# Loading the inputs of four stages from inside the stage ahead of them, in borrowed SBUF

**Trace summary.** How to read it: one execution, slowest core, us unless ns; L and a number is a source line. 1 busy time by engine, 2 the same in 40 slices (tenths; PEclk the granted TensorE clock), 3 DMA queues, 4 the chain that set the end, 5 groups by cost and what they waited for, 6 DMA issues and landing times. The chain is left out here.

```text
span 4354.7 us, 58485 instructions
## 1 busy us (share of the span) xinstructions
PE 3847.0 (88%) x21510; PEld 3156.3 (72%) x21510; DVE 2217.2 (51%) x4664; ACT 1848.4 (42%) x3120; POOL 197.1 (5%) x267
## 2 busy tenths in 40 slices
PE   6999988999867888887685688899999999999988
PEld 6899986777644554554353477798988989889886
DVE  5322227777666766683286333452543525335264
ACT  4111116666556776764442322242433424334243
POOL 0000000000111110100100001100000000000000
PEclk9999999999979999998897899999999999999999
DMA  4335445533132221201796746544443444444354
GB/s 135 111 125 157 125 127 125 103 82 87 37 67 63 45 45 24 43 14 21 196 355 185 216 149 224 184 126 164 141 168 128 146 164 146 164 134 160 132 175 144
DMA packets 556546, 558.98 MB, mean 128 GB/s; under 512 B 225921, under 2 KB 457361, under 8 KB 551997
## 3 DMA queue, kind: packets, MB, share of 16 engines
q1 hardware_dynamic: 539666, 500.61, 38.9%
q0 software_dynamic: 16592, 54.55, 4.0%
HBM read 444.70 MB, written 110.36 MB: 127 GB/s over the span
## 5 line engine op out<-in xcount | busy, mean ns | idle before, releaser
L2537 DVE TENSOR_TENSOR w_lo<-w_raw,w_hi 128x2048 fp32r<-128x2048 f32 x191 | 437.8, 2292 | 629.9 <-ACT w_hi L2503 613.6
L2503 ACT CAST w_hi<-w_raw 128x2048 fp32r<-128x2048 f32 x191 | 364.4, 1908 | 550.7 <-PE ps_y L2488 541.5
L2467 PE MATMUL ps_u<-h_hi,w_hi 128*128 128x384 f32 (+1 forms) x1536 | 505.0, 329 | 32.6 <-DVE w_lo L2537 21.3
L2468 PE MATMUL ps_u<-h_lo,w_hi 128*128 128x384 f32 (+1 forms) x1536 | 502.4, 327 | 0.0
L2469 PE MATMUL ps_u<-h_hi,w_lo 128*128 128x384 f32 (+1 forms) x1536 | 502.2, 327 | 0.0
L2486 PE MATMUL ps_y<-w_hi,hid_hi 128*128 128x512 f32 x1088 | 423.5, 389 | 0.5 <-DVE w_lo L2537 0.4
L2487 PE MATMUL ps_y<-w_lo,hid_hi 128*128 128x512 f32 x1088 | 423.4, 389 | 0.0
L2488 PE MATMUL ps_y<-w_hi,hid_lo 128*128 128x512 f32 x1088 | 423.3, 389 | 0.0
L353 PE MATMUL ps_u<-hT_hi,wi_hi 128*128 128x436 f32 (+1 forms) x920 | 339.5, 369 | 17.3 <-DVE hT_lo L482 14.2
L355 PE MATMUL ps_u<-hT_hi,wi_lo 128*128 128x436 f32 (+1 forms) x920 | 334.2, 363 | 0.0
L354 PE MATMUL ps_u<-hT_lo,wi_hi 128*128 128x436 f32 (+1 forms) x920 | 333.9, 363 | 0.0
(11 more groups left out here) (288 smaller groups left out, 7458.5 us busy)
## 6 DMA issues: line engine op xcount, KB each, us to landing
w_raw<-in_w_up SPq DMA_DIRECT2D x96, 1024.0 KB, 5.5
w_raw<-in_w_down SPq DMA_DIRECT2D x96, 1024.0 KB, 4.8
k_rows_b<-in_cache_b_k SPq DMA_DIRECT2D x32, 1024.0 KB, 11.7
v_rows_b<-in_cache_b_v SPq DMA_DIRECT2D x32, 1024.0 KB, 14.1
part_hi<-o_hi SPq DMA_DIRECT2D x68, 218.0 KB, 2.0
part_lo<-o_lo SPq DMA_DIRECT2D x68, 218.0 KB, 2.2
wi_raw<-in_w_in SPq DMA_DIRECT2D x18, 512.0 KB, 4.5
mx<-mixed SPq DMA_DIRECT2D x17, 512.0 KB, 6.4
```

The costliest lines, as they stand in the source:

```text
L2467: pe.matmul(out, w_hi[s][:, c], h_hi[:, k, 0:w], start=(k == 0), stop=False)
L2468: pe.matmul(out, w_hi[s][:, c], h_lo[:, k, 0:w], start=False, stop=False)
L2503: act.copy(w_hi[i % 2][:, :], raw[i % RAW][:, :]).then_inc(ev("w_hi"), 1)
L2537: nc.vector.tensor_tensor(w_lo[i % 2][:, :], raw[i % RAW][:, :], w_hi[i % 2][:, :].bitcast(FP32), ALU.subtract)\
```

**Starting point.**

| | before |
|---|---|
| median of 3 runs | 4363.95 us |
| profiled execution, its own time | 4356.52 us |
| its span | 4354.7 us |
| PE busy | 3847.0 us, 88% |
| DVE busy | 2217.2 us, 51% |
| ACT busy | 1848.4 us, 42% |
| mean DMA rate over the span | 128 GB/s |
| largest DMA rate in one of the 40 slices | 355 GB/s |
| mean granted TensorE clock | 0.949 |

**Task.**

```python
h = rmsnorm(x, g_attn)
a_q, a_k, a_v, i_q, i_k, i_w, b_q, b_k, b_v, f_z = split(h @ w_in)
logf = log_sigmoid(f_z + b_f)
# group A, 8 heads, 2 KV heads: an index picks 256 keys for each query
score = sum_h(i_w * relu(i_q . [cache_idx_k; i_k])), masked by chunks of 64
sel = top_k(score, 256)
out_a = softmax(a_q . [cache_a_k; a_k][sel] / 8 + rel_bias) @ [cache_a_v; a_v][sel]
# group B, 8 heads: causal, with a forget bias
f_cum = cumsum([cache_b_logf; logf])
out_b = softmax(b_q . [cache_b_k; b_k] / 8 + f_q - f_k, causal) @ [cache_b_v; b_v]
x = x + concat(out_a, out_b) @ w_o
x = x + square(relu(rmsnorm(x, g_mlp) @ w_up)) @ w_down
y = rmsnorm(x, g_final)     # all in float32; the new key, value and logf rows are outputs too
```

**Change tried.** Two regions on the right side of SBUF are made outside the stages: `loan_small` (one tile of 8 KB a partition, from `p1` to `p8`) and six slots of the same size (from `p9` to `p8`). Stages use them for tiles of their own while they need them, and hand them over. The following loads go into them (or into the next stage's own tiles) from the sync engine's program of the stage ahead:

- in `p1`, behind the store of unit 1 of its last block: Q and K of head 0, frames 0 to 511, for `p2`;
- in `p9`, behind its own loads: identity, queries, newest keys, index weights and all four pairs of cached index keys for `p3`;
- in `p3`, behind the loads of `logf`: five K quarters and seven V quarters for `p7` (12 MB);
- in `p7`, as its last K quarters have been turned: constants, queries of streams 0 and 1, eight K and eight V quarters for `p8` (4 MB). Masks are still loaded in `p8`.

In `p4`, the two first blocks of `w_up` and the first MLP inputs for `p5` are issued at tiles 6, 8, 10 and 12; before, at 8 (both blocks) and 9 (both inputs). The diff, cut to its core:

```diff
+class Loans:
+    SLOTS = 6
+    RELU, SCORES, WORK, TURNED = (0, 1, 2), (3, 4), 5, 2
+    INDEX_KEYS = (0, 1, 3, 4)
+    CACHE = (5, 0, 1, 3, 4, 2)
+    ...
+        self.small = stack.enter_context(nc.sbuf_tensor("loan_small", [P, 2048], FP32, side="right"))
 ...
 # p1, sync: 
             if step[0] == "unit":
                 store(step[1], step[2])
+                if step[1:] == (NB - 1, 1):
+                    for j in (part_no[BQ0, 1], part_no[BQ0, 1] - 1):
+                        sp.wait_ge(ev("st_part", j % 2), 32 * (j // 2 + 1))
+                    sp.wait_ge(ahead.ev("edges_set"), 1)
+                    ahead.load(sp)
 ...
+class ForgetInputs:
+    ...
+    def load(self, sp):
+        d, c = self.d, slice(0, BANK)
+        ...
+            sp.dma_start(tile[row:row + src.shape[0], :].bitcast(FP32), src).then_inc(self.ev("kq_first", 0), 16)
 ...
 # p2, tensor: head 0 reads its first 512 frames from there
+            qa, qb, ka, kb = q1[s][:, rows], q2[s][0:KX, rows], k1[s][:, cols], k2[s][0:KX, cols]
+            if h == 0 and g == 0:
+                qa, qb = own.q1[:, i * P:(i + 1) * P], own.q2[0:KX, i * P:(i + 1) * P]
+            if h == 0 and c == 0:
+                ka, kb = own.k1[:, 0:w], own.k2[0:KX, 0:w]
 ...
 # p9, sync, at the end:
+        sp.wait_ge(ev("weighted"), c0_of[NT])
+        sp.wait_ge(ahead.ev("cleared"), 1)
+        ahead.load_small(sp)
+        for pr in (0, 1):
+            ahead.load_keys(sp, pr)
+        sp.wait_ge(ev("mask_ready"), NT)
+        for pr in (2, 3):
+            ahead.load_keys(sp, pr)
 ...
 # p3, sync:
-        sp.dma_start(ident[:, :], d["consts"][:, C_ID:C_ID + P]).then_inc(ev("ident_in"), 16)
-        load_keys(0)
-        ...
-        for pr in range(1, NPR):
-            load_keys(pr)
         for a in range(DB):
             sp.dma_start(lfn[:, :, a, :], d["cache_b_logf"][0, a, :, :].rearrange("(k p) h -> p k h", p=P)).then_inc(ev("lf_in"), 16)
         sp.dma_start(lfs[:, :, :], d["s_b_logf"].rearrange("(b q) h -> q b h", b=DB)).then_inc(ev("lf_in"), 16)
+        ahead.load_k(sp, 0)
+        for n in range(NPR):
+            ahead.load_v(sp, n)
+            sp.wait_ge(ev("turned"), G * (n + 1))
+            ahead.load_k(sp, n + 1)
+        for n in range(NPR, ahead.NVQ):
+            ahead.load_v(sp, n)
         sp.wait_ge(ev("nf_hi"), 1)
         sp.dma_start(d["nfk"][:, :], nf_hi[:, :].bitcast(FP32)).then_inc(ev("st_nfk"), 16)
 ...
 # p7 and p8, sync:
+class CacheInputs:
+    NKQ, NVQ, NC, KEYS_AHEAD, VALUES_AHEAD = 6, 7, 4, 5, 7
+    ...
+class SampleInputs:
+    NKQ, NVQ, NC, KEYS_AHEAD, VALUES_AHEAD = 8, 8, 1, 8, 8
+    K_SLOTS, V_SLOTS = (1, 3), (4, 2)
+    ...
-        load_k(0)
-        load_k(1)
 ...
         sp.wait_ge(ev("zeroed"), 1)
         load_small(0)
-        for n in range(2, NKQ):
+        for n in range(own.KEYS_AHEAD, NKQ):
             load_k(n)
 ...
             sp.dma_start(score[:, :], d["sc_s"][:, :]).then_inc(ev("const_in"), 16)
+            ahead.load_small(sp)
         for n in range(NQ4):
-            load_v(n)
+            if n >= own.VALUES_AHEAD:
+                load_v(n)
 ...
+        if not sparse:
+            for a, last in ((0, 27), (4, 28)):
+                sp.wait_ge(ev("k_turned"), GQ * last)
+                for n in range(a, a + 4):
+                    ahead.load_k(sp, n)
+            for a, last in ((0, 29), (4, 30)):
+                sp.wait_ge(ev("k_turned"), GQ * last)
+                for n in range(a, a + 4):
+                    ahead.load_v(sp, n)
 ...
 # p4, sync:
-            if t == 8:
-                for i in range(ahead.RAW0):
-                    ahead.load_w(sp, i)
-            if t == 9:
-                ...
-                ahead.load_h(sp, 0, 3 * P)
+            if t in (6, 8):
+                ahead.load_w(sp, (t - 6) // 2)
+            if t in (10, 12):
+                ...
+                ahead.load_h(sp, 0, 3 * P, ((t - 10) // 2,))
```

More of the change, by code:

```diff
@@ L72, in _, with __init__, open @@
                         sp.sem_clear(sem)
+class Loans:
[3 more added lines that the diff above has]
+    CACHE = (5, 0, 1, 3, 4, 2)
+    def __init__(self, nc, stack):
+        self.nc, self.stack = nc, stack
+        self.small = stack.enter_context(nc.sbuf_tensor("loan_small", [P, 2048], FP32, side="right"))
+        self.small_r = nc.alloc_sbuf_tensor_at("loan_small_r", [P, 2048], F32R, offset=nc.sbuf_top)
+        self.slots = []
+    def open(self):
+        self.slots = [self.stack.enter_context(self.nc.sbuf_tensor(f"loan{i}", [P, 2048], FP32, side="right")) for i in range(self.SLOTS)]
 class Memory:
-    def __init__(self, nc, stack, side):
-        self.nc, self.stack, self.side = nc, stack, side
+    def __init__(self, nc, stack, side, loans):
+        self.nc, self.stack, self.side, self.loans = nc, stack, side, loans
     def sb(self, name, shape, dt=FP32):
@@ L120, in project_phase @@
     hT_lo = sb("hT_lo", [P, KD, TOK], F32R)
-    raw = [sb(f"wi_raw{i}", [P, KD, P]) for i in two]
+    raw = [mem.loans.small[:, i * DM:(i + 1) * DM].rearrange("p (k n) -> p k n", k=KD) for i in two]
     w_hi = [sb(f"wi_hi{i}", [P, KD, P], F32R) for i in two]
@@ L144, in project_phase @@
               ("bv", 3), ("bq", 3)]
-    NB = len(BLOCKS)
+    NB, BQ0 = len(BLOCKS), BLOCKS.index(("bq", 0))
     REL_AT, SPREAD = 10, 8
@@ L563, in _ @@
                 unit(step[1], step[2])
+                if step[1:] == (NB - 1, 0):
+                    dve.wait_ge(ev("w_split"), NB)
+                    ahead.set_edges(nc.vector)
             if step[0] == "forget":
@@ L671, in _, with h_start @@
     def _(sp):
+        def h_start(h):
+            return BANK if h == 0 else 0
         def load(h, c0, c1, sem_kq, sem_v):
@@ L680, in load @@
                                    (k2, 0, d["part_lo"][rows_k, c]), (k2, HD, d["nf_hi"][h:h + 1, c]), (k2, HD + 1, d["nf_lo"][h:h + 1, c]))):
-                if n == 4 and h < 2 and c0 == 0:
+                if h == 0 and c0 == 0:
+                    continue
+                if n == 4 and h < 2 and c0 == h_start(h):
                     sp.wait_ge(ev("ones_set"), h + 1)
@@ L727, in score @@
             rows, cols = slice(t * P, (t + 1) * P), slice(c * BANK, c * BANK + w)
-            pe.matmul(out, q1[s][:, rows], k1[s][:, cols], start=True, stop=False)
-            mm = pe.matmul(out, q2[s][0:KX, rows], k2[s][0:KX, cols], start=False, stop=c < g)
+            qa, qb, ka, kb = q1[s][:, rows], q2[s][0:KX, rows], k1[s][:, cols], k2[s][0:KX, cols]
[3 more added lines that the diff above has]
+                ka, kb = own.k1[:, 0:w], own.k2[0:KX, 0:w]
+            pe.matmul(out, qa, ka, start=True, stop=False)
+            mm = pe.matmul(out, qb, kb, start=False, stop=c < g)
             if c == g:
@@ L871, in __init__ @@
         self.keys = {"index": mem.sb("k_index_sp", [P, 1, SEQ], F32R), "head": mem.sb("k_head_sp", [P, KVA, SEQ], F32R)}
-        self.q_hi = {k: [mem.sb(f"q_hi_{k}0_sp", [P, 8, P], F32R)] for k in ("index", "head")}
-        self.q_lo = {k: [mem.sb(f"q_lo_{k}0_sp", [P, 8, P], F32R)] for k in ("index", "head")}
+        lent = [mem.loans.small_r[:, i * 8 * P:(i + 1) * 8 * P].rearrange("p (h n) -> p h n", h=8) for i in range(2)]
+        self.q_hi = {"index": [mem.sb("q_hi_index0_sp", [P, 8, P], F32R)], "head": [lent[0]]}
+        self.q_lo = {"index": [mem.sb("q_lo_index0_sp", [P, 8, P], F32R)], "head": [lent[1]]}
         self.ident = mem.sb("ident_sp", [P, P])
@@ L946, in prompt_sparse_phase @@
     mask = [sb(f"mask{i}", [P, SEQ], mybir.dt.bfloat16) for i in two]
-    score = [sb(f"score{i}", [P, SEQ]) for i in two]
-    work = sb("work", [P, SEQ])
-    relu = [sb(f"relu{i}", [P, BANK]) for i in range(NR)]
+    slots = mem.loans.slots
+    score, work = [slots[i] for i in mem.loans.SCORES], slots[mem.loans.WORK]
+    relu = [slots[mem.loans.RELU[i // 4]][:, i % 4 * BANK:(i % 4 + 1) * BANK] for i in range(NR)]
     probs = [sb(f"probs{i}", [P, GH, SEQ]) for i in two]
     pT = [sb(f"pT{i}", [P, BANK]) for i in range(NPT)]
-    outT = [sb(f"outT{i}", [P, BANK]) for i in two]
+    outT = [slots[mem.loans.TURNED][:, (2 + i) * BANK:(3 + i) * BANK] for i in two]
     mixed = [sb(f"mix{i}", [P, GH, HD]) for i in range(4)]
@@ L1487, in _ @@
                 select(t, step)
+                if (t, step) == (NT - 1, "mask"):
+                    dve.wait_ge(ev("weighted"), c0_of[NT])
+                    ahead.clear(nc.vector)
 SCH = [(c, min(BANK, LS - c)) for c in range(0, LS, BANK)]
@@ L1498, in batches, with __init__, load_keys, clear @@
         one(b)
+class IndexInputs:
+    SLOT = 32
+    LOADS = 2 + 2 * DB + 2 + HI
+    def __init__(self, mem, ev, d):
+        self.ev, self.d = ev, d
+        npr = DB // 2
+        lent, at = mem.loans.slots[2], {}
+        c = 0
+        for name, n in (("q", npr * P), ("ident", P), ("selq", self.SLOT), ("iw", DB), ("kTn", npr * DS)):
+            at[name] = lent[:, c:c + n]
+            c += n
```

(140 more changed lines are left out.)

62 lines of the change are left out of this document (21 added, 41 removed).

**Effect.** The kernel now needs 1.0% less time.

The changed kernel takes 4322.1 us, the median of 4 runs (4317.97 to 4326.61), against 4365.42 us before (its three runs above and a fourth). The ratio is 0.9897 with a 95% interval of 0.9882 to 0.9911: 43 us faster by the medians. The profiled execution's span went from 4354.7 to 4317.9 us, 36.8 us less.

The account below looks back on a forecast made before the run. The prediction took the kernel, where the change acts, to be bound by the starts of its stages, with TensorE idle. Its terms summed to 66 us, less 4 for delayed stores, giving 4302 us, range 4272 to 4330.

Parts of the forecast that it names:

- the samples' index stage: Samples' index stage: with all its inputs already in SBUF, 7.5 + 12 = 19 us would go.
- the 4 us set aside for delayed stores: End of the samples' index stage: small stores may queue behind the 12 MB loaded there; 4 us taken off the gain.
- the samples' sparse stage: Samples' sparse stage: about 4 and 17 us of the key waits and perhaps 5 of the masks go, 26 us.
- their forget stage: Samples' forget stage: about 4 us at its hole, some 4 from later key waits, about 6 from index scores: 14 us.
- the output projection: Output projection: spreading out its loads was counted as 2 us of gain.
- The prompt's forget stage: Start of the prompt's forget stage: about 5 of 20.9 us go, since three constants are still loaded there.
- The first hole and the two later key waits: Samples' forget stage: about 4 us go at the first hole, some 4 more from the two later waits for keys.
- about 6 us of its wait for the index scores would go: Samples' forget stage: about 6 us go because the index scores no longer queue behind 4 MB of keys.
- all 17 us of the second key wait would go: Samples' sparse stage: of its two holes for keys, about 17 us go at the second.

**Why the prediction was right in direction and 20 us off in size.**

It forecast 4302 us, in a range of 4272 to 4330, from 62 us of gain; 4322 us and 43 us were measured. The mechanism was right: the kernel stood still at the starts of stages for loads that nothing but the end of a block held back, and issuing them a stage earlier took part of these waits away. By the two profiled executions, with 62 us forecast and 36.8 found, the terms were further off than the sum, and errors of both signs made up for one another in part, which is luck: the samples' index stage gave 5 us more than forecast and the 4 us set aside for delayed stores were not needed; the samples' sparse stage gave 9 less, their forget stage 7 to 8 less, the output projection 8 less, and the time up to the end of the prompt's attention, which scatters by as much between executions, 8 less.

**The main cause of the outcome is the index stage of the samples.** With its inputs loaded a stage ahead, its first transposes follow the block's end after 9.4 us of idle TensorE in place of 16.2, and the 12.1 us that the score waited for queries and weights are gone; in the trace the hole and the stage are 23.8 us shorter. With this part alone put back, the kernel took 4350.2 us, 28 us of the gain of 43, and both waits stood in the trace again (16.6 and 12.0 us). The forecast had 19 us for it. It was low because it counted the two waits alone. The stage itself became 17.0 us shorter: 12.1 are the score's wait, 2.0 a wait for the next pair's keys, and the other 2.9 are matmuls that ran faster. Before, with TensorE mostly idle from 2053 to 2069 us, its granted clock was 0.50 (1.2 GHz) and the same four matmuls took 2.08 us; without the waits it was 1.00 (2.4 GHz) and they took 1.13 us; with the part put back they took 2.08 us again. Of the 28 us in the run, some 3.6 are not these loads themselves: with them put back, the 12 MB behind them held up the store that ends the stage.

**The samples' forget stage was forecast at 14 us and is worth 7 to 11.** With its 12 MB put back alone, the kernel took 4332.8 us, 10.7 more; the two traces of before and after differ by 6.5. The first hole and the two later key waits gave 4.7 and 4.5 us, as forecast. The step that failed is that about 6 us of its wait for the index scores would go. That wait is 5.3 us after and 6.4 before. Counted from the stage's first issue, the scores did come 9.6 us earlier, but without the key waits TensorE reached them 8.5 us earlier too: the forecast counted the same time twice. The scores are still issued 7.7 us behind the block's start, behind 16 other loads. In the two traces the first score comes 9.7 us earlier behind the index stage's end, and the stage's own end only 6.5; no run explains the difference.

**The samples' sparse stage was forecast at 26 us and is worth 13 to 17:** 16.8 in the two traces, 12.9 when its loads were put back (4335.0 us). The step that failed is that all 17 us of the second key wait would go. Just behind the keys stood the masks, which the stage must load itself, since the stage ahead writes them at its end. With the keys there, TensorE waits 10.7 us for the first mask in place of 17.0 for keys, and 9.7 for the second in place of 16.2; the first hole is 3.4 shorter. So the second key wait gave 6.3 us and not 17. A wait that ends last hides the one that ends next to last.

**The spread loads of the output projection were counted as 2 us of gain and cost 5 to 6.** Each issue of 1 to 1.6 MB by itself puts one load of the mixed rows late, by 2.9 to 5.8 us; bunched into two bursts they make two such waits, spread over four tiles they make four. With the bunching put back the stage took 248.7 us in place of 255.2. The kernel took 4316.7 us, the lowest median of all, though its interval overlaps that of the changed kernel.

**The prompt's forget stage was counted as 5 us and shows no gain that stands out from the scatter.** TensorE does start 5.0 us earlier, but VectorE is filling four tiles until 661.8 us and evicts the first score only 1.3 us earlier than before. Moving these fills to GpSimd made the eviction another 2.7 us earlier and not the kernel (4323.8 us). Putting the load back into the stage made 4325.5 us, inside the scatter. Where the rest goes was seen in one respect only: the granted clock of this stage differs between executions. Between 690 and 800 us it was 1.00 before (2.4 GHz throughout) and 0.94 after, so part of that stretch ran at 1.2 GHz. In another kernel with the same program up to there, the one with the output projection's loads bunched, it was 1.00 and the stage ended 4.3 us earlier than in the changed kernel (1169.7 and 1174.0 us; 1171.2 before). That the clock alone accounts for it was not shown, and whether this early load is worth anything stays open.

**The 4 us taken off for stores behind the 12 MB** were not paid: 9.3 us from the index stage's last store to the next block's first issue, 9.5 before. They are real where the loads come later: with the index inputs put back into their stage, the same 12 MB were still under way at that store and that time was 12.9 us.

The Trainium skill's page "DMA: Bandwidth & Descriptors", section "Rules for kernel authors", says to issue a DMA early and wait on its semaphore late, so that its fixed cost overlaps. The trace agrees where that was done: at the samples' index stage TensorE waits for the block's end alone, 9.4 us, and for no load. It shows the cost where it was not: the identity of the samples' forget stage, issued at 2110.68 us, lets TensorE start at 2112.55 us, 1.9 us later.

**What to carry to other kernels.**

Value a load that is moved ahead by the wait that it ends, and then look for the load that would end that wait next: here 2 MB and a few dozen small loads were worth 28 us, and 12 MB of cache rows 11. What stays at a stage's start is the end of the block ahead (from its last store's issue to the next first issue 9.3 us behind the samples' index stage and 7.3 behind their forget stage) and whatever the stage ahead writes last, so those loads should be issued first. Big loads that are not urgent are best put into as few bursts as possible next to a stage that loads tile by tile: here each burst made one tile late.

**What the runs showed of the hardware that was not expected.**

The same program of the prompt's forget stage, in five kernels that differ only behind it, took 512.6, 513.2, 513.4, 513.7 and 516.8 us from first to last matmul (with the bunched MLP loads, the sparse stage's loads, the 12 MB and the index inputs put back, and as changed): 4 us of scatter, nearly as much as its early load was forecast to bring. Between 690 and 800 us their granted clock was, in the same order, 1.00, 0.97, 0.95, 0.95 and 0.94. In the samples' forget stage the granted clock, taken in stretches of 25 us, alternated between 0.86 and 1.00 before from the second stretch on, and from the second stream on, the first transposes of one stream came 24.8 to 26.5 us behind those of the stream ahead.

A fill of 64 partitions by 2048 floats took 1.80 us on GpSimd and 1.76 us on VectorE; on GpSimd four of them started 1.74 us apart, on VectorE 2.14.
